# Memory keys and values in three split passes, and the state-space outputs summed in another form

## The diff under test

The memory products go from float32 to three split passes. GpSimd copies the high part of each of the 14 weight units, VectorE subtracts it from the raw unit in place, ScalarE copies the high part of the normalised memory, and VectorE makes its low part. The memory is normalised ahead of the first convolution. The last value chunk, which is still float32 and late, reads the memory again from the input, with the gain put on by VectorE and the root by ScalarE; the copy in DRAM goes. The order of the chunks becomes `mk0 mk1 mk2 mv0 mv1 mk3 mv2`. For the first tile, the gelu's tanh moves behind the gates. In the state-space stage the sums within the tokens change their operands: they come out turned, and only the carried part is turned afterwards; the last turned tile is taken ahead of two merges.

```diff
-FILL = [[], ["mk0", "lg1"], ["mk1", "lg2"], ["mk2", "lg3"], ["mk3", "q0"], ["mv0", "q1"], ["mv1", "r0"], ["mv2", "r1"]]
+FILL = [[], ["mk0", "lg1"], ["mk1", "lg2"], ["mk2", "lg3"], ["mv0", "q0"], ["mv1", "q1"], ["mk3", "r0"], ["mv2", "r1"]]
...
+            def memory_hi(t):
+                for i in range(2):
+                    u = UAT[f"{FILL[t][0]}.{i}"]
+                    loaded(pool, u)
+                    if t > 1 and i == 0:
+                        ready(pool, FILL[t - 1][0])
+                    pool.tensor_copy(MWh[:, i], raw(u)).then_inc(S("mw_hi"), 1)
+                    pool.wait_ge(S("mw_hi"), 2 * t - 1 + i)
+            pool.wait_ge(S("consts"), 1)
+            memory_hi(1)
             pool.wait_ge(S("small_in"), 16 * 6)
             for t in range(DT):
+                if t + 2 < DT:
+                    memory_hi(t + 2)
                 pool.wait_ge(S("u_raw"), t + 1)
...
+            def memory(t):
+
+                name = FILL[t][0]
                 u = UAT[f"{name}.0"]
-                loaded(pe, u)
-                loaded(pe, u + 1)
+                pe.wait_ge(S("mw_lo"), 2 * t)
                 begin(name)
                 for m in range(2):
...
+                    for k in range(DT):
+                        Xh, Xl = MEMh[k // 4][:, k % 4], MEMl[:, k]
+                        ms = slice(m * P, (m + 1) * P)
+                        if name[:2] == "mk":
+                            out, Al = bank(name)[:, m * M:(m + 1) * M], Wl[:, (u + m) % SLOTS, k]
+                            passes = ((MWh[:, m, k], Xh), (MWh[:, m, k], Xl), (Al, Xh))
+                        else:
+                            s = u % SLOTS
+                            out = bank(name)[:, m * CH:(m + 1) * CH].rearrange("p (s f) -> p s f", f=P)
+                            passes = ((Xh[:, ms], MWh[:, :, k]), (Xl[:, ms], MWh[:, :, k]), (Xh[:, ms], Wl[:, s:s + 2, k]))
+                        for p, (A, X) in enumerate(passes):
+                            mm = pe.matmul(out, A, X, start=k + p == 0, stop=k == DT - 1 and p == 2)
...
+            def memory_lo(t):
+                for i in range(2):
+                    u = UAT[f"{FILL[t][0]}.{i}"]
+                    dve.wait_ge(S("mw_hi"), 2 * t - 1 + i)
+                    tt(Wl[:, u % SLOTS], raw(u), MWh[:, i].bitcast(F32), SUB).then_inc(S("mw_lo"), 1)
...
+                if t + 2 < DT:
+                    memory_lo(t + 2)
+                if t == DT - 2:
+                    r_gate(1)
                 dve.wait_ge(S("u"), t + 1)
                 link(dve.tensor_tensor_scan(T1[:, 0:XCW], A[:, 0:XCW], U[:, 0:XCW], 0.0, MUL, ADD))
...
-                conv(t, [PV[:, t, V_CW + j:V_CW + j + 1] for j in range(CW)], PV[:, t, V_CB:V_CB + 1], 0, LCT[:, t], "lct")
-                dve.sem_inc(S("conv"), 1)
                 if t == 0:
                     dve.wait_ge(S("mem_rs"), 1)
                     for k in range(DT):
                         ins = stt(MEM[:, k], MEM[:, k], PV[:, k, V_NMEM:V_NMEM + 1], MRS, MUL, MUL)
                     ins.then_inc(S("mem_n"), 1)
+                conv(t, [PV[:, t, V_CW + j:V_CW + j + 1] for j in range(CW)], PV[:, t, V_CB:V_CB + 1], 0, LCT[:, t], "lct")
+                dve.sem_inc(S("conv"), 1)
+                if t == 0:
+                    for i in range(2):
+                        dve.wait_ge(S("mem_rs"), 2 + i)
+                        ks = slice(4 * i, 4 * i + 4)
+                        ins = tt(MEMl[:, ks], MEM[:, ks], MEMh[i][:].bitcast(F32), SUB)
+                    ins.then_inc(S("mem_n"), 1)
+                    memory_lo(1)
...
-                    mm = pe.matmul(bank(f"ya{g}")[:, h % 8 * HD:(h % 8 + 1) * HD], RM[:, h], XDT[:, h * HD:(h + 1) * HD],
-                                   start=True, stop=True)
...
+                            mm = pe.matmul(bank(name)[r, t % 4 * P:(t % 4 + 1) * P], XDT[:, h * HD:(h + 1) * HD], RM[:, h],
+                                           start=True, stop=True)
...
+            take_turned(len(XBC_ORDER) - 1)
             merge(1, 2)
             merge(1, 3)
-            take_turned(len(XBC_ORDER) - 1)
...
```

More of the change, by code:

```diff
@@ L168, in plan @@
             jobs += turned(XBC_ORDER[n - 1])
[L169 to L172, removed]
+        jobs += [f"sg{c}" for c in decays_at(n)]
         if n >= 2 and n % 2 == 0:
             chunk(f"z{n // 2 - 1}")
+            if n == 4:
+                jobs += ["cb0", "cb1", "tot", "sgs"]
         elif n >= 3:
@@ L184, in plan @@
     chunk("og2_1")
-    jobs += ["yi0", "yi1", "ys0", "ys1", "ya0", "yb0"]
+    jobs += ["ya0", "ya1", "yas", "yi0", "yi1", "ys0", "ys1"]
     chunk("og2_2")
-    jobs += ["ya1", "yb1"] + [f"yt{u}" for u in range(4)]
+    jobs += ["yt0", "yts", "yt1"]
     chunk("og2_3")
@@ L246 @@
 RING_AT = {name: n for n, name in enumerate(RING)}
+assert all(UAT[f"mv{c}.0"] % SLOTS < SLOTS - 1 for c in range(3))
 assert all(UAT[f"k{c}.0"] % SLOTS < SLOTS - 1 for c in range(2)) and RING_AT["k0.0"] % HI_SLOTS == 0
@@ L271, in build_program @@
         sizes = {"raw": SLOTS * DT * P, "hi": HI_SLOTS * DT * P, "h_lo": DT * T, "h_hi": DT * T, "HTA": 2 * D,
-                 "KEA": PT * 512, "L": 7 * LBUF, "XR": PT * 512}
+                 "KEA": PT * 512, "L": 7 * LBUF, "XR": PT * 512, "GA": 4 * D, "MG": DT * NO}
         places, end = {}, 0
@@ L303, in build_program @@
         QK = sb("QK", [P, 2, GH, NO])
-        GA = sb("GA", [P, 4 * D])
+        GA = at("GA", "GA", [P, 4 * D])
+        MWh = at("MWh", "GA", [P, 2, DT, P], F32R)
+        MEMl = at("MEMl", "GA", [P, DT, M], F32R, 2 * D)
+        MEMh = [at("MEMh0", "KEA", [P, DT // 2, M], F32R, PRE + 1040), at("MEMh1", "MG", [P, DT // 2, M], F32R)]
         hO = sb("hO", [P, DT, NO])
-        MG = sb("MG", [P, DT, NO])
+        MG = at("MG", "MG", [P, DT, NO])
         RZ = sb("RZ", [P, DT, NO])
@@ L336, in build_program @@
         SQP = KEA[:, PRE:PRE + 2 * T].rearrange("p (i n) -> p i n", i=2)
-        WAX = GA[:, 0:D].rearrange("p (t m) -> p t m", t=DT)
+        WAX = XR[:, 2 * LBUF:2 * LBUF + D].rearrange("p (t m) -> p t m", t=DT)
         RSB0 = SG[:, 0].rearrange("p h v -> p (h v)")
@@ L379, in build_program @@
         SQ0 = lb[5][:, 0:T]
+        RSM = PV[:, 0:2, V_LAM]
         MRS = BF[:].rearrange("p i n -> p (i n)")[:, 0:M]
@@ L405, in build_program @@
         k_scr = nc.dram_tensor("k_scr", [P, DT, M], F32, kind="Internal").ap()
-        m_scr = nc.dram_tensor("m_scr", [P, DT, M], F32, kind="Internal").ap()
         v_scr = nc.dram_tensor("v_scr", [P, 2, D], F32, kind="Internal").ap()
@@ L576, in _ @@
                 pool.sem_inc(S("u"), 1)
-                if t == 0:
-                    pool.wait_ge(S("mem_n"), 1)
-                    pool.dma_start(m_scr, MEM).then_inc(S("mem_out"), 16)
+            for i in range(4):
+                pool.wait_ge(S(f"keys_out{i}"), 16)
             for i in range(3):
@@ L604, in _ @@
             ready(pool, "st1")
-            pool.wait_ge(S("mem_out"), 16)
-            pool.dma_start(MEM3, m_scr).then_inc(S("kv_back"), 16)
+            pool.dma_start(MEM3, I["memT"]).then_inc(S("kv_back"), 16)
         @block.tensor
@@ L657, in _ @@
             pe.wait_ge(S("consts"), 1)
-            def memory(name):
-                if name[:2] == "mk":
-                    return owned(name, MEM, M)
+            def memory(t):
+                name = FILL[t][0]
                 u = UAT[f"{name}.0"]
-                loaded(pe, u)
-                loaded(pe, u + 1)
+                pe.wait_ge(S("mw_lo"), 2 * t)
                 begin(name)
                 for m in range(2):
[L666 to L670, removed]
+                    for k in range(DT):
[10 more added lines that the diff above has]
+                            mm = pe.matmul(out, A, X, start=k + p == 0, stop=k == DT - 1 and p == 2)
+                    if m == 0 and u in HALF_AT:
+                        mm.then_inc(S("w_half"), 1)
                 done(mm, name)
@@ L701, in _ @@
             pe.wait_ge(S("mem_sum"), 1)
-            total("nm", [MSQ[0][:, 0]], M)
+            begin("nm")
+            pe.matmul(bank("nm")[:, 0:M], ones[:], MSQ[0][:, 0], start=True, stop=True)
+            for m in range(2):
+                mm = pe.matmul(bank("nm")[:, M + m * SH:M + (m + 1) * SH], MSQ[0][:, 0, m * P:(m + 1) * P], ones[:, 0:SH],
+                               start=True, stop=True)
+            done(mm, "nm")
             def turn_dt():
@@ L729, in _ @@
                 if t == 1:
-                    pe.wait_ge(S("mem_n"), 1)
-                memory(FILL[t][0])
+                    pe.wait_ge(S("mem_n"), 2)
+                memory(t)
                 if t == 1:
@@ L932, in _ @@
                     turn_tile(XBC_ORDER[n - 1])
-                if n == 4:
-                    products_cb()
                 for c in decays_at(n):
@@ L938, in _ @@
                     owned(f"z{n // 2 - 1}", hO)
+                    if n == 4:
+                        products_cb()
                 elif n >= 3:
```

(135 more changed lines are left out.)

## What the kernel has to compute

```python
def memory_kv(mem, g, wk, wv):
    mn = rmsnorm(mem, g)
    return ((mn @ wk).reshape(b_, m_, XA_HEADS, XA_HD), (mn @ wv).reshape(b_, m_, XA_HEADS, XA_HD))

def ssd_chunked(x, dt, a, bm, cm, h0):
    ...
        cb = jnp.einsum('bign,bjgn->bijg', ci, bi)
        m = cb[..., None] * decay * dti[:, None]
        y = jnp.einsum('bijgh,bjghp->bighp', m, xi)
        y = y + jnp.einsum('bign,bghpn->bighp', ci, h) * jnp.exp(cum)[..., None]
    ...

def hybrid_layer(x, mem_k, mem_v, ...):
    b_lru = y_lru @ W['w_lru_out']
    ...
    y = (y + W['ssd_d'].astype(jnp.float32)[:, None] * sx.astype(jnp.float32)).astype(x.dtype)
    y = grouped_rmsnorm(y.reshape(b_, l_, SSD_WIDTH) * jax.nn.silu(sz), W['ssd_norm'], SSD_GROUPS)
    ...
    x = x + merged @ W['w_mix_out']
    x = x + cross_attention(rmsnorm(x, W['norm_xattn']), mem_k, mem_v, W['w_xq'], W['w_xo'])
```

## The kernel as it stood

| what | value |
|---|---|
| time, median of 2 runs | 862.79 us (846.99 and 878.6) |
| the profiled execution | 847.61 us, span of its slowest core 846.0 us |
| TensorE (PE) busy | 817.8 us, 97% |
| VectorE (DVE), ScalarE (ACT), GpSimd (POOL) busy | 387.0, 296.9, 29.8 us |
| share of TensorE in the chain that ended last | 88% |
| PE waits: start for split activations; 68.63 us; prefix states (L896 <- DVEq L1962) | 12.8; 2.4; 2.0 us |
| granted TensorE clock over the span; from 70 to 90 us; from 610 to 630 us | 0.986 to 0.988; 0.94; 0.79 |
| the GpSimd copy of 128x1024 float32 (L585) | 1.0 us |

### Its profile

How to read it: one execution, slowest core, us unless ns; L and a number is a source line. 1 busy time by engine, 2 the same in 40 slices (tenths; PEclk the granted TensorE clock), 3 DMA queues, 4 the chain that set the end, 5 groups by cost and what they waited for, 6 DMA issues and landing times.

```text
span 846.0 us, 16118 instructions; the slowest of 8 cores (842.6 to 846.0 us)
## 1 busy us (share of the span) xinstructions
PE 817.8 (97%) x5806; PEld 762.6 (90%) x5806; DVE 387.0 (46%) x652; ACT 296.9 (35%) x540; POOL 29.8 (4%) x60
## 2 busy tenths in 40 slices
PE   3998999999989999999999999999999999999996
PEld 3898999999878988899899999999779989999996
DVE  3883666575463263201456676876244121222111
ACT  6727686866984142111323122231030030100100
POOL 1000011111110000000000000001000000000000
PEclk9999999999989999999999999999989999999999
DMA  8723543234501235235332424326938837798984
GB/s 241 247 78 109 188 125 100 91 124 137 162 26 66 101 124 163 72 107 190 103 113 84 141 79 134 113 75 210 319 109 243 274 126 232 256 280 288 286 277 148
DMA packets 39520, 134.16 MB, mean 159 GB/s; under 512 B 6177, under 2 KB 7201, under 8 KB 38802
## 3 DMA queue, kind: packets, MB, share of 16 engines
q1 hardware_dynamic: 35378, 119.20, 44.6%
q0 software_dynamic: 1520, 8.42, 3.0%
q10 hardware_dynamic: 2544, 5.51, 2.0%
HBM read 127.77 MB, written 5.34 MB: 157 GB/s over the span
## 4 chain that ended last, share of the span: by engine, by line
PE 88%; DVE 5%; ACT 3%; issue 2%; DMA 1%; DVEq 0%; SPq 0%; ACTq 0%
PE PS L644 32%; PE PS L630 21%; PE PS L767 5%; PE PS L1167 5%; PE PS L808 5%; PE PS L689 3%; PE PS L670 3%; PE PS L829 2%; PE PS L621 2%; DVE L L1635 2%; PE PS L720 1%; DVE L L1638 1%; PE PS L1126 1%; DMA hX<-xP 1%; ACT XR L1183 1%
## 5 line engine op out<-in xcount | busy, mean ns | idle before, releaser
L644 PEld LDWEIGHTS PS<-hO,W 128*128 128x128 f32 x1024 | 127.2, 197 | 6.3 <-issue 5.2
L644 PE MATMUL PS<-hO,W 128*128 128x136 f32 x1024 | 130.3, 288 | 2.4 <-ACT L L1183 2.4
L630 PE MATMUL PS<-Hh,Wh 128*128 128x344 f32 x392 | 126.9, 324 | 0.0
L630 PE MATMUL PS<-Hl,Wh 128*128 128x344 f32 x392 | 125.2, 319 | 0.0
L630 PE MATMUL PS<-Hh,Wl 128*128 128x344 f32 x392 | 125.2, 319 | 0.0
L644 PE MATMUL PS<-L,W 128*128 128x136 f32 x832 | 97.7, 279 | 0.7 <-DVEq L2117 0.7
L644 PEld LDWEIGHTS PS<-L,W 128*128 128x128 f32 x832 | 97.0, 190 | 1.1 <-issue 1.0
L630 PEld LDWEIGHTS PS<-Hh,Wh 128*128 128x128 f32 x392 | 73.7, 188 | 0.7 <-issue 0.7
L630 PEld LDWEIGHTS PS<-Hl,Wh 128*128 128x128 f32 x392 | 73.7, 188 | 0.0
L630 PEld LDWEIGHTS PS<-Hh,Wl 128*128 128x128 f32 x392 | 73.7, 188 | 0.0
L1183 ACT ACTIVATE L<-PS 128x336 f32<-128x336 f32 (+3 forms) x96 | 31.7, 366 | 55.2 <-PE PS L778 24.4
(11 more groups left out here) (345 smaller groups left out, 1321.9 us busy)
## 6 DMA issues: line engine op xcount, KB each, us to landing
W<-wch SPq DMA_DIRECT2D x211, 512.0 KB, 4.9
hX<-xP SPq DMA_DIRECT2D x8, 516.0 KB, 11.4
XR<-xT ACTq DMA_DIRECT2D x5, 448.0 KB, 4.3
L<-xT ACTq DMA_DIRECT2D x3, 448.0 KB, 3.5
GA<-memT SPq DMA_DIRECT2D x2, 512.0 KB, 16.7
m_scr<-GA POOLq DMA_DIRECT2D x1, 1024.0 KB, 7.3
L<-vs POOLq DMA_DIRECT2D x1, 1024.0 KB, 12.9
HA<-kts POOLq DMA_DIRECT2D x1, 1024.0 KB, 16.7
```

The costliest lines, as they stand in the source:

```text
L630: mm = pe.matmul(bank(f"{name}:{g}")[0:m, 0:n], A[:, k], X[:, k, c0:c0 + n], start=k + p == 0, stop=k == DT - 1 and p == 2)
L644: mm = pe.matmul(bank(job)[:, i * n:(i + 1) * n], raw(u)[:, k], X[:, k], start=k == 0, stop=k == DT - 1)
```

## On the chip

The kernel now needs 0.75% less time.

The changed kernel takes 840.88 us (median of 11 runs) against 847.27 us for the kernel before (median of 10), a ratio of 0.9925 with a 95% interval of 0.9915 to 0.9935: 6.4 us less. The profiled execution took 841.55 us, its slowest core 840.0 us.

The account below looks back on a forecast made before the run. TensorE was taken as the bound, busy 817.8 of 846.0 us. Savings of 10 + 2 + 1 + 4 us against 5.5 + 2 given back made about 9.5 of 847 us, so 838 us, range 828 to 849.

Parts of the forecast that it names:

- the price of a split product at full clock: Seven memory chunks: each split matmul of 256 columns was taken at 0.12 us, 336 of them making 40.3 us.
- The wait of 2.35 us at the first tile: TensorE's wait at 68.63 us, which may be saved because the first tile's gates no longer wait for the gelu.
- the slow chunk behind it: Chunk after the 68.63 us wait, at 5.61 against 3.87 us: the 1.7 us it lost may be saved.
- The first memory chunk: It now waits for VectorE: expected some 3 to 4 us late, with nearly 2 us of lower clock behind it.
- 10 us of products saved: TensorE's seven memory chunks: 40.3 us as split products instead of 50.4 us in float32, 10 us less.
- GpSimd's copies run beside this and should cost nothing.: Memory part: GpSimd's copies were said to run beside the other work, at no cost in time.
- 2 us for the later low parts: Later memory chunks need low parts just after the ScalarE and VectorE gate chain, whose slack is small: 2 us added.
- strongest case against itself: Late low parts stall TensorE 2.5 us per seven chunks, clock falls nearly 2 us each: 860 us; over 2% slower, 0.05.
- about 3 us for the state-space part: State-space stage: reordered sums should remove a 2.0 us wait, and their matmuls save about 1 us more.

## Review

### Why the time came out inside the range, by another way than the prediction's

The main cause of the 6.4 us is the state-space part: with that part alone the kernel took 836.7 us against 847.3 us before, a gain of 10.5 us. The memory part, which was to bring most of the gain, costs time: with it alone the kernel took 850.2 us at best, some 3 us more. The prediction of 838 us, with 828 to 849, met the measured 840.9 us by luck: two errors of opposite sign, some 10 us too much for the memory part and 7.5 us too little for the state-space part, nearly cancelled.

**Right: the price of a split product at full clock.** It was put at 0.12 us, and at full clock they start every 0.12 us in the trace, 5.8 us for a chunk of 48. The wait of 2.35 us at the first tile and the slow chunk behind it went too. The first memory chunk came 1.7 us late, with no fall of the clock, where 3 to 4 us and nearly 2 us of clock were set aside.

**Wrong: 10 us of products saved.** The seven chunks were to take 40.3 us against 50.4 us in float32. By starts in the trace they take 44.3 us against 49.4 us, 5.1 us less: three of them, behind waits of TensorE, run in part at the lower clock (a matmul every 0.21 instead of 0.12 us) and take 7.0, 7.3 and 6.8 us.

**Wrong: "GpSimd's copies run beside this and should cost nothing."** With the copies left out for all chunks but the first, and all else kept, the kernel took 836.4 us in one run, 4.5 us less than with them. They overlap the convolutions on VectorE: in the second tile the three instructions took 4.97 us with them and 4.10 us without.

**Wrong: 2 us for the later low parts.** With VectorE's subtractions cut to an eighth, for all chunks but the first, the kernel took 830.6 us in one run, 10.3 us less. They stand between the product of the scan's input and the scan, where VectorE waited anyway until GpSimd had masked that input, and so looked free. They are indeed done 2.1 us before the scan starts; but the masking grew from 2.1 to 3.0 us beside them and a one-column copy ahead of it from 0.2 to 1.1 us, and the scan starts 4.8 us after its product instead of 3.0 us, in each of the six tiles that have such subtractions. With the short ones it is 3.0 to 3.1 us again; six times 1.7 us is about the whole of the 10.3. The Trainium skill, in "SBUF — State Buffer", section "Who interferes with whom", says that a VectorE instruction with two SBUF inputs contends with a GpSimd instruction that reads SBUF, the later one standing still until the first is done. The trace agrees: in the first of these tiles the second subtraction ended near 83.4 us, and the mask, which takes 2.1 us where nothing holds it up, was done 2 us later, near 85.4 us.

With all of the subtractions moved ahead of the gates, the mask took 2.1 us again in all six tiles and the kernel 837.8 us, 3.1 us less. That is less than 10.3 us because in that place the subtractions cost time of their own: in three of the six tiles VectorE had at most 0.4 us idle there for their 2.4 us, and these tiles took 0.2 to 0.7 us longer from scan to scan, in spite of the faster mask. What it would bring to free the mask and the convolutions at once was not tried.

Together this turned the first stage round. TensorE saved 5.1 us of products there, but the chain of ScalarE, VectorE and GpSimd became the bound: TensorE waited 13.5 us in the stage instead of 4.6, its granted clock fell to 0.91 of full speed from 130 to 170 us where it had been 1.00, and the next stage began 5.7 us later (250.0 against 244.3 us). The prediction had named this way, late low parts with stalls and falls of the clock behind them, as its strongest case against itself, at 860 us; part of it came true, and only 2 us were set aside for it. Of the six chunks behind the first, two waited for their low parts, 2.6 us in all, and ran 2.8 us longer at the lower clock; the longest wait, 4.5 us, was for a gate of VectorE.

**Wrong: about 3 us for the state-space part.** It was read as a 2.0 us wait and 1 us of matmuls. The wait was right: with the two merges put first again it returned, 2.0 us, and the kernel took 842.6 us, 1.7 us more. The sums within the tokens saved 2.8 us instead of 1. Left out altogether were the turns of the outputs into the layout of the output product, 4.5 to 1.6 us, and the two chunks for the own tokens between these steps, 5.5 and 6.1 us to 3.8 and 3.7 (on the other seven cores only the second of them was slow): there TensorE's granted clock had been at 0.5 of full speed (1.2 GHz) from 620 to 625 us, and 0.79 on average from 610 to 630 us, and the page before showed the dip. With the sums in their new form and order it stays at 1.00 from 585 to 635 us, and at 1.00 also when the 2.0 us wait is back, so that wait alone was not what lowered it; with the memory part alone, and the sums as before, it still fell to 0.50 from 620 to 626 us. Which piece of the rest keeps the clock up, the form of the sums, their place ahead of the carried states, or the end of the wait in the turns, was not tried one by one and stays open.

### What to carry to other kernels

Work added to an engine that is idle in its shares is free only if no neighbour on the chain is slowed by it: look at what runs on VectorE and GpSimd at the same moment, and compare the length of the same instruction before and after. When TensorE is 97% busy and the other engines finish only just in time for it, taking work off TensorE shows first how fast their chain is, and each wait that appears can cost clock as well. Read the granted clock stretch by stretch before costing a stage: a stretch at half clock, as from 620 to 625 us here, holds more time to win than its instruction counts say.

### What the runs showed of the hardware that was not expected

GpSimd can hold up VectorE as well as the other way round. With the subtractions cut to 128 columns, the timeline of VectorE shows the first in 0.29 us and the second, which started just as GpSimd's mask did, in 2.19 us:

```profile
80.73 0.29 DVE L1691 TENSOR_TENSOR Wl<-W,MWh 128x128 fp32r<-128x128 f32 x1 [0.26 <-DVE L L1691]
81.19 2.19 DVE L1691 TENSOR_TENSOR Wl<-W,MWh 128x128 fp32r<-128x128 f32 x1 [0.17 <-issue]
```

GpSimd's mask of the same tile ran from 81.12 us for 2.11 us and was not slowed; the small subtraction, 0.29 us long by itself, ended only 0.15 us after it, near 83.4 us.
